# Expert loop of an MoE layer: the pick wait moved behind the gate-up product, weight transfers of 2 MB, the down product with its contraction halves outermost

## What was changed

It makes three edits. TensorE waits for `pick` ahead of the gather blocks, and no longer ahead of the gate-up product. The weights of the two experts of a pair lie side by side in memory and in the tiles, so one transfer brings 2 MB with 16 KB for each partition, where two brought 1 MB with 8 KB each. The down product runs through all four output quarters for the first half of the contraction (`f == 0`), then for the second, and each half of the down weights is reloaded as soon as that half has been used.

```diff
-    wgu_t = [at("wgu0", 0, [P, 4, 4, 2 * FE]), at("wgu1", 160, [P, 4, 4, 2 * FE])]
+    wgu_t = [at(f"wgu{c}", (0, 16, 160, 176)[c], [P, 2, 4, 2 * FE]) for c in range(4)]
...
-        def load_down(pair):
+        def load_down(pair, it):
             for c in range(2):
-                for j in range(2):
-                    sp.dma_start(wd_t[j][:, c, :], wd[pair * 2 + j, c]).then_inc(d_full[c], 16)
+                if it is not None:
+                    sp.wait_ge(ex["d_free"] if c == 0 else ex["y_ps"], (it if c == 0 else it * 4) + START)
+                sp.dma_start(wd_t[c][:, :, :], wd[pair, c]).then_inc(d_full[c], 16)
 
         def load_pair(it, pair):
 
             for c in range(4):
-                for j in range(2):
-                    sp.wait_ge(ex["gu_free"], it * 4 + (c - 3) + START)
-                    sp.dma_start(wgu_t[j][:, c, :, :], wgu[pair * 2 + j, c]).then_inc(gu_full[c], 16)
-            sp.wait_ge(ex["y_ps"], it * 4 + START)
-            load_down(pair)
+                sp.wait_ge(ex["gu_free"], it * 4 + (c - 3) + START)
+                sp.dma_start(wgu_t[c][:, :, :, :], wgu[pair, c]).then_inc(gu_full[c], 16)
+            load_down(pair, it)
...
                         pe.wait_ge(ex["xg_dve"], b * (2 * PAIRS + 4) + (pair * 2 + 4) + START)
-                        pe.wait_ge(ex["pick_ok"], b * (QUADS + 2) + (four * 2 + (u // 2 + 2)))
...
-                        pe.wait_ge(gu_full[c], it * 32 + 32)
+                        pe.wait_ge(gu_full[c], it * 16 + 16)
...
-                                                      wgu_t[j][:, c, k, :], start=c == 0 and k == 0, stop=c == 3 and k == 3)
+                                                      wgu_t[c][:, j, k, :], start=c == 0 and k == 0, stop=c == 3 and k == 3)
...
                     pe.wait_ge(ex["pt_ok"], it + START)
+                    if half == 0:
+                        pe.wait_ge(ex["pick_ok"], b * (QUADS + 2) + (four * 2 + (u // 2 + 2)))
...
-                    for c in range(4):
-                        if c == 2:
-                            pe.wait_ge(ex["xg_act"], b * (2 * PAIRS + 4) + (pair * 2 + 6) + START)
-                        if c == 3:
-                            pe.wait_ge(ex["xg_dve"], b * (2 * PAIRS + 4) + (pair * 2 + 6) + START)
-                        for f in range(2):
-                            pe.wait_ge(d_full[f], it * 32 + 32)
+                    for f in range(2):
+                        pe.wait_ge(d_full[f], it * 16 + 16)
+                        for c in range(4):
+                            if f == 0 and c == 2:
+                                pe.wait_ge(ex["xg_act"], b * (2 * PAIRS + 4) + (pair * 2 + 6) + START)
+                            if f == 0 and c == 3:
+                                pe.wait_ge(ex["xg_dve"], b * (2 * PAIRS + 4) + (pair * 2 + 6) + START)
                             for j in range(2):
                                 mi = nc.tensor.matmul(bank[(4, 5, 0, 1)[c]][CAP * j:CAP * j + CAP, :],
                                                       eactT[:, f, CAP * j:CAP * j + CAP],
-                                                      wd_t[j][:, f, c * 512:(c + 1) * 512], start=f == 0, stop=f == 1)
-                        mi.then_inc(ex["y_ps"], 1)
+                                                      wd_t[f][:, j, c * 512:(c + 1) * 512], start=f == 0, stop=f == 1)
+                            if f == 0 and c == 3:
+                                mi.then_inc(ex["d_free"], 1)
+                            if f == 1:
+                                mi.then_inc(ex["y_ps"], 1)
...
-                for j in range(2):
-                    act.dma_start(wgu_t[j][:, u // 4 - 1, :, :], wgu[j, u // 4 - 1]).then_inc(gu_full[u // 4 - 1], 16)
-        for j in range(2):
-            act.dma_start(wgu_t[j][:, 3, :, :], wgu[j, 3]).then_inc(gu_full[3], 16)
+                act.dma_start(wgu_t[u // 4 - 1][:, :, :, :], wgu[0, u // 4 - 1]).then_inc(gu_full[u // 4 - 1], 16)
+        act.dma_start(wgu_t[3][:, :, :, :], wgu[0, 3]).then_inc(gu_full[3], 16)
...
-        "wgu": gate_up.reshape(E, 4, 4, P, 2 * FE).transpose(0, 1, 3, 2, 4),
-        "wd": v["w_exp_down"][0].reshape(E, 2, P, D),
+        "wgu": gate_up.reshape(PAIRS, 2, 4, 4, P, 2 * FE).transpose(0, 2, 4, 1, 3, 5),
+        "wd": v["w_exp_down"][0].reshape(PAIRS, 2, 2, P, D).transpose(0, 2, 3, 1, 4),
```

More of the change, by code:

```diff
@@ L291, in build_trunk @@
          "gu_free wslot_ok y_split pick_ok pickw_ok ga_ps xg_act xg_dve gu_ps th_ok a_ok ch at_ps at_ok pt_ps pt_ok y_ps y_ok "
-         "sc_ps acc_ok zero round_end out_ok g2".split()}
+         "sc_ps acc_ok zero round_end out_ok g2 d_free".split()}
     gu_full = [sem(f"expert_gu_full{c}") for c in range(4)]
@@ L320, in _ @@
                 sp.dma_start(raw[u][:, :], units[r * RAW + u]).then_inc(raw_full[u], 16)
-        def load_down(pair):
+        def load_down(pair, it):
             for c in range(2):
-                for j in range(2):
-                    sp.dma_start(wd_t[j][:, c, :], wd[pair * 2 + j, c]).then_inc(d_full[c], 16)
+                if it is not None:
+                    sp.wait_ge(ex["d_free"] if c == 0 else ex["y_ps"], (it if c == 0 else it * 4) + START)
+                sp.dma_start(wd_t[c][:, :, :], wd[pair, c]).then_inc(d_full[c], 16)
         def load_pair(it, pair):
             for c in range(4):
-                for j in range(2):
-                    sp.wait_ge(ex["gu_free"], it * 4 + (c - 3) + START)
-                    sp.dma_start(wgu_t[j][:, c, :, :], wgu[pair * 2 + j, c]).then_inc(gu_full[c], 16)
-            sp.wait_ge(ex["y_ps"], it * 4 + START)
-            load_down(pair)
+                sp.wait_ge(ex["gu_free"], it * 4 + (c - 3) + START)
+                sp.dma_start(wgu_t[c][:, :, :, :], wgu[pair, c]).then_inc(gu_full[c], 16)
+            load_down(pair, it)
         sp.wait_ge(sh["dps"], 8)
         sp.wait_ge(rt["rounds_ok"], 1)
-        load_down(0)
+        load_down(0, None)
         with sp.Fori(1, PAIRS) as pair:
@@ L361, in build_trunk @@
     started += [mg[n] for n in "block_ok gate_ok mul_ok".split()] + [og["res_ok"]]
-    started += [ex[n] for n in "a_ok acc_ok at_ps ga_ps gu_free pt_ok pt_ps xg_act xg_dve y_ok y_ps y_split".split()]
+    started += [ex[n] for n in "a_ok acc_ok at_ps d_free ga_ps gu_free pt_ok pt_ps xg_act xg_dve y_ok y_ps y_split".split()]
     @block.gpsimd
```

## The computation

```python
def expert_block(args):
    e, tok, wr = args
    xb = h[tok]                                   # rows of the tokens that chose expert e
    y = (jax.nn.silu(xb @ w_gate[e]) * (xb @ w_up[e])) @ w_down[e]   # 2048 -> 256 -> 2048
    return y * wr[:, None].astype(h.dtype)
...
routed = jax.ops.segment_sum(ys.reshape(R, D), row_tok, num_segments=N)
```

## Baseline

| | |
|---|---|
| median time (3 runs) | 2402.61 us (2395.14 to 2402.74) |
| profiled execution: time, span | 2401.82 us, 2400.0 us |
| busy: PE, VectorE, ScalarE | 2253.6, 1186.0, 681.4 us |
| expert loop, 1500 to 1800 us: PE busy, granted clock, DMA share, rate | 285.43 us, 0.98, 0.98, 405 GB/s |
| gate-up product, busy over the loop | 457.1 us |
| down product, busy over the loop | 226.8 us |

### Profiler output for the unedited kernel

One profiled execution on the slowest core, in us unless ns is written; L12 is line 12 of the kernel. 1 busy time (PEld: TensorE's weight loads), 2 busy tenths in 40 slices (PEclk: granted clock), 3 DMA queues, 4 the chain that ended last, 5 costly groups with the idle time before them and its releaser, 6 DMA issues.

```text
span 2400.0 us, 33409 instructions
## 1 busy us (share of the span) xinstructions
PE 2253.6 (94%) x12790; PEld 1629.5 (68%) x12790; DVE 1186.0 (49%) x1428; ACT 681.4 (28%) x728; POOL 46.2 (2%) x36
## 2 busy tenths in 40 slices
PE   7999999999979999999997799999999999999995
PEld 7999999998968888888886644444444444444442
DVE  5356576666665445454456733333333333333335
ACT  4343433343333434334333211111111111111111
POOL 0000000001020000000000100000000000000000
PEclk9999999999989999999998899999999999999997
DMA  7444444344435555555574289999999999999993
GB/s 260 147 167 141 150 141 168 141 150 141 141 123 193 193 192 192 192 192 214 206 306 176 88 352 412 410 411 411 391 400 410 411 411 390 400 411 410 410 394 139
DMA packets 89099, 635.28 MB, mean 265 GB/s; under 512 B 10417, under 2 KB 10545, under 8 KB 12225
## 3 DMA queue, kind: packets, MB, share of 16 engines
q1 hardware_dynamic: 85968, 618.92, 65.9%
q10 hardware_dynamic: 2304, 10.49, 1.1%
q0 software_dynamic: 752, 4.75, 0.5%
HBM read 632.02 MB, written 2.10 MB: 264 GB/s over the span
## 4 chain that ended last, share of the span: by engine, by line
PE 88%; DVE 7%; ACT 2%; issue 2%; DMA 1%; DVEq 0%; ACTq 0%; SPq 0%
PE bank L270 25%; PE bank L252 19%; PE bank L793 19%; PE bank L825 9%; PE bank L761 6%; PE bank L771 5%; PE bank L497 3%; DVE wlo L1086 2%; ACT whi L850 1%; DMA raw<-units 1%; DVE cv L1194 1%; DVE pick L1546 0%; ACT ye_hi L1075 0%; PE bank L733 0%; DVE pickw L1553 0%
## 5 line engine op out<-in xcount | busy, mean ns | idle before, releaser
L1086 DVE TENSOR_TENSOR wlo<-raw,whi 128x2048 fp32r<-128x2048 f32 x204 | 472.4, 2317 | 458.8 <-ACT whi L850 457.2
L850 ACT ACTIVATE whi<-raw 128x2048 fp32r<-128x2048 f32 x204 | 390.2, 1913 | 503.7 <-PE bank L270 368.3
L793 PE MATMUL bank<-wgu,xg 128*64 128x512 f32 x2048 | 457.1, 605 | 50.5 <-DVE pick L1546 50.5
L793 PEld LDWEIGHTS bank<-wgu,xg 128*64 128x64 f32 x2048 | 150.2, 140 | 354.0 <-issue 354.0
L252 PE MATMUL bank<-xhi,whi 128*128 128x256 f32 x896 | 261.3, 292 | 8.2 <-DVE wlo L1086 8.2
L252 PE MATMUL bank<-xlo,whi 128*128 128x256 f32 x896 | 254.0, 283 | 0.0
L252 PE MATMUL bank<-xhi,wlo 128*128 128x256 f32 x896 | 253.9, 283 | 0.0
L1587 DVE SCALAR_TENSOR_TENSOR eact<-eth,bank 128x256 f32<-128x256 f32 x32 | 13.5, 421 | 434.9 <-ACT eth L1059 434.9
L825 PE MATMUL bank<-wd,eactT 128*64 128x512 f32 x1024 | 226.8, 595 | 0.0
L270 PE MATMUL bank<-whi,xhi 128*128 128x512 f32 x512 | 201.1, 393 | 9.6 <-DVE yT L1345 9.6
L270 PE MATMUL bank<-whi,xlo 128*128 128x512 f32 x512 | 200.2, 391 | 0.0
(11 more groups left out here) (333 smaller groups left out, 3392.6 us busy)
## 6 DMA issues: line engine op xcount, KB each, us to landing
wgu<-wgu SPq DMA_DIRECT2D x248, 1024.0 KB, 13.2
raw<-units SPq DMA_DIRECT2D x210, 1024.0 KB, 4.8
wd<-wd SPq DMA_DIRECT2D x128, 1024.0 KB, 8.7
wgu<-wgu ACTq DMA_DIRECT2D x8, 1024.0 KB, 9.8
h<-xtok POOLq DMA_DIRECT2D x2, 1024.0 KB, 8.5
out<-acc SPq DMA_DIRECT2D x4, 512.0 KB, 2.6
poolmix<-poolm ACTq DMA_DIRECT2D x4, 256.0 KB, 4.6
poolwt<-poolw ACTq DMA_DIRECT2D x4, 256.0 KB, 4.5
```

Source lines behind the costliest of these rows:

```text
L793: mi = nc.tensor.matmul(bank[3][CAP * j:CAP * j + CAP, :], buf[:, 4 * c + k, CAP * (2 * half + j):CAP * (2 * half + j + 1)], wgu_t[j][:, c ...
L850: nc.scalar.activation(whi[u % SPLIT][:, :], raw[u % RAW][:, :], ACT.Copy).then_inc(hi_done, 1)
L1086: V.tensor_tensor(wlo[u % SPLIT][:, :], raw[u % RAW][:, :], whi[u % SPLIT][:, :].bitcast(f32), ALU.subtract).then_inc(lo_done, 1)
```

## Measured

New time over old: 0.9745, so faster.

The changed kernel takes 2337.94 us (median of 4, 2335.51 to 2341.88); the kernel before, over all its runs beside it, 2399.94 us. The ratio is 0.9745, 95% interval 0.972 to 0.977. The profiled execution took 2341.88 us, with a span of 2340.1 us: 59.9 us less than the span of before.

What follows compares the result with a forecast made beforehand. With the pick wait gone, transfers were to bound the expert loop: 59.0 us for two pairs instead of 61.28, over 16 double pairs 36 us saved, giving 2366 us (2348 to 2383), between 2376 at 422 GB/s and 2352 with TensorE as limit.

Steps and rivals of the forecast that it cites:

- the next limit: Expert loop: with the wait gone, transfers bound it, 25.17 MB per two pairs, 59.6 us at 422 GB/s; TensorE needs 58.0.
- a third effect: DMA queue in the expert loop: its dip to 160 and 319 GB/s over 4 us, once in two pairs, should close.
- The loop then hangs on the transfers: Expert loop after the change: transfers set the time, 59.6 us for two pairs at 422 GB/s, 59.0 in the estimate.
- The wait, at 3.28 us in the sum: TensorE empty ahead of the gate-up product until VectorE writes the pick: 3.28 us of 61.28 us for two pairs.
- the best case (2352 us): Expert loop: larger rows fast enough for TensorE to be the limit, so all 50.5 us of waiting go.
- The row of 50.5 us: Profile figure for TensorE's wait for the pick over the whole expert loop, ahead of gate-up products: 50.5 us.
- The drop of the rate at the end of the down product: DMA queue falls to 160 and 319 GB/s over 4 us; asking for half the down weights earlier should close it.
- The rival, slower transfers with larger rows: Expert-loop loads: 2 MB transfers with 16 KB rows run slower; at 400 GB/s near 2429 us; chance of slower 0.06.

## Review

### Why the prediction was right in its direction and wrong in its size

The main cause of the gain is the moved pick wait: TensorE no longer stands empty ahead of every second gate-up product, and its clock no longer falls behind that. With the wait put back alone, and all else changed, the kernel took 2398.19 us, the time of before (ratio 0.9993, 0.9982 to 1.0003); moved alone in the old kernel it gave 2354.04 us, 44 of the 62 us. The larger rows add 14.7 us to that gain (2352.66 us with the 8 KB rows put back alone), but only once the wait is gone. The new order of the down product adds some 3 us, which the traces show (with the old order put back alone the loop took 904.3 us, with the new one 900.9) and the times barely do (2342.95 us against 2337.94).

The forecast was 2366 us, 2348 to 2383; measured were 2337.94 us, 62 us saved instead of 36. It named the wait as what is removed, and said that the transfers would be the next limit; both came true, the second only late in the loop. The 36 us were 16 double pairs at 61.28 - 59.0 us: some 52 us for the wait (3.28 each), less 16 us for the transfers, which were to hold a double pair at 59.0 us where TensorE needs 58.0. Both terms had the wrong size, and the account of a third effect was wrong. An interval below is the time from one tanh on ScalarE to the next; there is one tanh in a pair, right behind the gate-up product.

- **"The loop then hangs on the transfers", at 59.0 us for every double pair: 16 us charged, 5.5 us measured.** The rate was about right: 428 GB/s, so 12.58 MB in 29.4 us for a pair, 58.7 us for two. But the limit was charged to all 16 double pairs. Every chunk's load begins when its buffer is free. At the start of the loop it landed 14.6 us after its issue, and it is used only some 25 us after it (an estimate: 28.88 less a quarter of the product's 13.90 us). A pair takes TensorE 28.88 us and the transfers 29.37 us, so each pair uses up 0.49 us of that lead: 19 pairs, about 9 us, and the time from issue to landing grew by the same 9 us (14.6 to 23.8). Only the last 12 intervals were lengthened by the transfers, and that cost 11 x 0.48 + 0.25 = 5.5 us in all. With the down weights loaded for the first pair alone (2330.79 us; the result is another one) every interval was 28.9 us and the loop was shorter by 5.4 us.
- **The wait, at 3.28 us in the sum and 50.5 us in the best case (2352 us): 63.4 us measured.** The row of 50.5 us counts only the empty time before the first product, and 1.6 us of it stand ahead of the first pair. An interval with the wait is 32.37 us against 28.90: 3.47 us for each of 15, 52 us. And behind five of the 15 waits the granted clock was 0.50 for the start of the next product, which cost 1.5 or 2.8 us each, 11.4 us. The forecast put that at nothing. Idle time cannot show it, since a product at half clock counts as busy; it stood in the mean of the gate-up product (605 ns; 593 after) and in the granted clock of 0.98 over the stretch. With the wait filled with products, too many of them (2429.67 us), the clock stayed at 1.00 and none of the 15 intervals was longer than the others, so the lower clock is the wait's doing.
- **The drop of the rate at the end of the down product, put down to down weights asked for too late.** It closed, as forecast, but not for that reason: it was an effect of the wait. TensorE needed 61.3 us for two pairs and the transfers 59.6, so the queue ran empty once per double pair. With the wait moved alone and the down weights still asked for at the end, the rate was a flat 422 GB/s; with the wait put back alone and the weights asked for early, it still fell, to 172 and 188 GB/s. Asking earlier gave 3.4 us of lead, once.

The sum as measured: 52 + 11.4 - 5.5 = 58 us in the loop, which is what the traces show (959.2 to 900.9 us); the rest of the 59.9 us between the two profiled executions, under 2 us, lies at the loop's two ends.

The rival, slower transfers with larger rows, did not occur: 428 against 422 GB/s.

The Trainium skill (TensorE: Matmul & The Clock Gate, section "Why this matters for your kernels") tells to keep gaps between bursts of matmuls short, since the clock falls behind a long one. This case's traces agree in part: the only gaps in the loop of the kernel before were the pick waits of 3.2 to 3.3 us; 0.50 was granted behind five of them, and behind the other ten the clock did not fall.

### What to carry to other kernels

Price a wait on TensorE by the interval from one event per iteration to the next, not by the idle row alone: what comes behind the wait can be slow too, and a product at half clock hides in busy time. Where two limits lie close, ask how long the lead of the faster one lasts: a transfer that is 1.7% too slow (29.37 us for 28.88) costs nothing until its buffered lead is used up, which here took 19 of 31 iterations. And a gain of a faster stream can be zero while another wait stands in the way, so edits made together should be tried each way round: the larger rows were worth 14.7 us with the wait gone and nothing with it in place.

### What the runs showed of the hardware

- The same wait of 3.2 to 3.3 us lowered the granted clock to 0.50 behind some of its instances and not behind others: five of the 15 intervals of the kernel before, seven of 15 with the wait put back into the changed kernel. The costs were 1.5 to 2.8 us (intervals of 33.8 to 35.2 us against 32.4). In the kernel before, the clock fell behind two waits in a row, not behind the next three, behind the next two again (at 1684, 1748, 1994, 2058 and 2304 us); no run here shows what selects them.
- 2 MB transfers with 16 KB rows ran at 428 GB/s, 1 MB with 8 KB rows at 422, both steady over hundreds of microseconds. Whether the size of the row or of the transfer makes the difference was not tried.
- The Trainium skill (DMA: Bandwidth & Descriptors, section "Where 436 GB/s comes from") says that a core's loads from HBM are held to about 358 GB/s. With this one core busy they ran at 422 and 428 GB/s here, near the 425 GB/s that the same section gives for a transfer of 16 MB, and the measurement decides.
